# An attention stage's instruction orders by due time, with the gate's operand read in memory order

**Profiler page.** The page is one execution under the profiler, slowest core; times in us unless marked ns, Lnnn a source line. Parts: engine busy times, 40 slices in busy tenths (PEclk is TensorE's granted clock), DMA queues, the critical chain, the costliest instruction groups (busy, mean ns, idle before and its releaser), DMA issues.

```text
span 1893.6 us, 25568 instructions; the slowest of 8 cores (1871.5 to 1893.6 us)
## 1 busy us (share of the span) xinstructions
PE 1581.4 (84%) x7766; PEld 709.8 (37%) x7766; DVE 1072.0 (57%) x1965; ACT 880.9 (47%) x1263; POOL 510.4 (27%) x658
## 2 busy tenths in 40 slices
PE   1657668777897999998998777787798999999995
PEld 0333224343333344444443323343332444444442
DVE  6663576987443666565335256698745473242334
ACT  3634558877782432111124366687788340302123
POOL 4244604766221002222310320277621000000000
PEclk9888789999998999999999888899999999999997
DMA  9753705443549052323332840434332702323203
GB/s 181 220 145 103 95 7 109 89 95 57 105 92 185 19 112 45 67 62 73 69 87 106 181 87 5 110 82 89 64 74 67 160 3 45 67 38 74 45 1 134
DMA packets 95140, 163.14 MB, mean 86 GB/s; under 512 B 36784, under 2 KB 55856, under 8 KB 89248
## 3 DMA queue, kind: packets, MB, share of 16 engines
q0 software_dynamic: 37616, 76.11, 25.6%
q1 hardware_dynamic: 57392, 85.40, 14.2%
HBM read 195.55 MB, written 42.01 MB: 125 GB/s over the span
## 4 chain that ended last, share of the span: by engine, by line
PE 56%; DVE 18%; issue 9%; POOL 6%; DMA 5%; ACT 5%; SPq 0%; DVEq 0%; ACTq 0%; POOLq 0%
PE pp L1954 17%; PE pp L1930 16%; PE pp L1498 5%; PE pp L1519 5%; PE pp L1908 3%; DVE Qr L827 2%; PE pp L1245 2%; PE pp L1607 2%; DVE Xr L1708 2%; DVE Xr L1645 2%; PE pp L643 1%; DMA Ur<-wada 1%; DVE Xr L1629 1%; ACT Nr L637 1%; DMA ndk<-Xr 1%
## 5 line engine op out<-in xcount | busy, mean ns | idle before, releaser
L1532 ACT ACTIVATE Xr<-pp 128x1024 bf16<-128x1024 f32 x416 | 411.2, 1024 | 121.3 <-PE pp L1498 116.3
L1930 PE MATMUL pp<-Hr,Vr 128*128 128x512 bf16 x1536 | 341.0, 382 | 0.0
L1954 PE MATMUL pp<-Kr,Vr 128*128 128x512 bf16 x1536 | 338.0, 382 | 0.0
L1940 ACT ACTIVATE Vr<-pp 128x512 bf16<-128x512 f32 x192 | 114.5, 598 | 441.9 <-PE pp L1930 429.4
L1519 PE MATMUL pp<-Xr,Vr 128*128 128x512 bf16 (+1 forms) x896 | 258.8, 370 | 46.3 <-DVE Xr L1645 46.3
L1498 PE MATMUL pp<-Qr,Kr 128*128 128x512 bf16 (+1 forms) x896 | 254.5, 372 | 31.1 <-DVE Qr L1411 15.8
L1963 DVE SCALAR_TENSOR_TENSOR Xr<-pp,mod_sb,Xr 128x512 f32<-128x512 f32 x192 | 143.2, 750 | 160.6 <-PE pp L1954 159.4
L1930 PEld LDWEIGHTS pp<-Hr,Vr 128*128 128x128 bf16 x1536 | 150.9, 99 | 182.6 <-issue 5.9
L1954 PEld LDWEIGHTS pp<-Kr,Vr 128*128 128x128 bf16 x1536 | 150.9, 98 | 182.3 <-issue 4.6
L1946 DVE TENSOR_TENSOR Kr<-Vr 128x512 bf16<-128x512 bf16 x192 | 90.1, 477 | 192.7 <-ACT Vr L1940 192.6
L1245 PE MATMUL pp<-Hr,Xr 128*128 128x512 bf16 x480 | 135.0, 435 | 23.2 <-DVE Xr L1371 10.8
(11 more groups left out here) (215 smaller groups left out, 2018.7 us busy)
## 6 DMA issues: line engine op xcount, KB each, us to landing
Vr<-w POOLq DMA_DIRECT2D x32, 1024.0 KB, 10.7
Ur<-wada POOLq DMA_DIRECT2D x80, 256.0 KB, 4.3
Xr<-xT SPq DMA_DIRECT2D x4, 2048.0 KB, 15.2
Xr<-prm_dr SPq DMA_DIRECT2D x16, 512.0 KB, 3.9
Xr<-tab_dr SPq DMA_DIRECT2D x16, 384.0 KB, 4.5
xpark<-Xr SPq DMA_DIRECT2D x3, 2048.0 KB, 6.5
yT<-Xr SPq DMA_DIRECT2D x3, 2048.0 KB, 6.3
Xr<-win POOLq DMA_DIRECT2D x20, 256.0 KB, 6.7
```

What stands on the lines that cost most here:

```text
L1532: act.activation(out=pT[i % 3], in_=PP[i % 2][:, :], func=AF.Exp, scale=UNITS[u][1]["sc"]).then_inc(*a_ex.mark((l, i)))
L1930: ins = pe.matmul(bank(b), lhsT=W1V[n % 4][:, c, m0:m0 + 128], rhs=Ht[:, c, g * 512:(g + 1) * 512], start=(c == 0), stop=(c == 7))
L1940: act.activation(out=rl[n % 4], in_=bank(PBANK["w1", l, q, g, j]), func=AF.Relu).then_inc(*a_rl.mark((l, q, g, j)))
L1954: ins = pe.matmul(bank(b), lhsT=W2V[2 + j // 4][:, j % 4, f * 128:(f + 1) * 128], rhs=aT[:, j, g * 512:(g + 1) * 512], start=(j == 0), sto ...
```

**Old kernel.**

| what | value |
|---|---|
| time, median of 3 runs | 1894.13 us |
| the profiled execution's own time, span of its slowest core | 1894.65 us, 1893.6 us |
| spans of the 8 cores | 1871.5 to 1893.6 us |
| PE, DVE, ACT, POOL busy, share of the span | 84%, 57%, 47%, 27% |
| exponentials (L1532 ACT) | 416 of 1024 ns, 121.3 us idle before them |
| score products (L1498 PE), value products (L1519 PE) | 896 of 372 ns, 896 of 370 ns |
| second layer's exponentials, first and last start | 1191.3 and 1473.7 us |

**Computes.**

```python
def attend(q, k, v, scale):                      # per head
    s = jnp.einsum('bqhgd,bkhd->bhgqk', q * scale, k)
    return jnp.einsum('bhgqk,bkhd->bqhgd', jax.nn.softmax(s, axis=-1), v)

def diff_attention(q, k, v, p, lam_init):
    o1 = attend(q[..., 0, :], k[..., 0, :], v, scale)
    o2 = attend(q[..., 1, :], k[..., 1, :], v, scale)
    return rmsnorm(o1 - lam * o2, p['diff_subln_g']) * (1.0 - lam_init)

def ssm_mixer(u, h0_re, h0_im, p):
    ...                                          # scans in two directions give y
    g = jax.nn.gelu(y.reshape(b, t, SSM_WIDTH))
    z = g @ p['ssm_w_glu']
    return z[..., :SSM_WIDTH] * jax.nn.sigmoid(z[..., SSM_WIDTH:]), ...

def layer(x, mod, p, lam_init, ctx, angs):
    mix, st = token_mixers(h, p, lam_init, ctx, angs)   # concat(o_diff, o_gqa, o_ssm, o_mla) @ w_out
    x = x + g1 * mix
    return x + g2 * sq_relu_mlp(h2, p), st
```

**Patch.** The orders are found by another simulation. Each kind of work has a length until its result and a length for which it holds its engine (`KIND`). Each piece of side work gets a latest start, followed back from the end of the stage (235 us) and, for the copies out of PSUM, from the start of the next units at 1.12 us a step; an engine takes the ready piece with the earliest latest start, where it took the lowest class number. On TensorE, ready side work goes ahead of the steps; on ScalarE it alternates by a balance of time owed. VectorE is kept free when a unit is about to end.

A value product pair is emitted as two pieces, `pve` for the even head and `pvo` for the odd. In a unit's first step the odd one is emitted one step later. The even head's copy waits for the even product alone, by a new semaphore.

The gate's two products per operand read `ygT` in the order in which it lies in memory, so their result has the columns in another order; VectorE's two operations on it, `z2c` and `zout`, put them back in token order as they read PSUM.

```diff
+KIND = dict(
+    score=("pe", 0.59, 0.435), pve=("pe", 0.37, 0.218), pvo=("pe", 0.37, 0.218), S=("pe", 0.49, 0.33), y=("pe", 0.58, 0.41),
+    dsum=("pe", 0.38, 0.22), z2=("pe", 0.59, 0.44), z1=("pe", 0.59, 0.44), ada=("pe", 0.34, 0.2),
+    exp=("act", 1.02, 0.93), ral=("act", 0.63, 0.53), rae=("act", 0.63, 0.53), drl=("act", 0.7, 0.6), dre=("act", 0.64, 0.54),
+    ye=("act", 0.52, 0.42), yl=("act", 0.61, 0.51), yx=("act", 0.52, 0.42), ze=("act", 0.63, 0.53), zl=("act", 0.72, 0.62),
+    zx=("act", 0.63, 0.53),
+    ce=("dve", 1.4, 1.33), co=("dve", 1.4, 1.33), rr=("dve", 0.53, 0.46), rt=("dve", 0.7, 0.63), dif=("dve", 0.79, 0.72),
+    dsq=("dve", 0.8, 0.73), dout=("dve", 0.8, 0.73), dec=("dve", 0.9, 0.83), T=("dve", 1.08, 1.01), scan=("dve", 1.65, 1.58),
+    HT=("dve", 1.6, 1.53), ys=("dve", 0.54, 0.47), z2c=("dve", 0.69, 0.62), zout=("dve", 0.69, 0.62), adac=("dve", 0.21, 0.14),
+    un=("pool", 1.29, 1.29), W=("pool", 1.04, 1.04), HP=("pool", 2.0, 2.0), ysq=("pool", 0.95, 0.95), yw=("pool", 0.58, 0.58),
+    yz=("pool", 0.99, 0.99), yk=("pool", 1.17, 1.17), yg=("pool", 1.1, 1.1), adai=("pool", 0.57, 0.57), wo=("pool", 0.56, 0.56))
+SIGNAL, TILE_LANDS, PARAMS_LAND, YG_LANDS = 0.15, 4.6, 8.0, 20.0
+FREES = dict(S="T", y="ys", dsum="drl", z2="z2c", z1="zout", ada="adac")
+ODD_LATER = True
...
+    def put(name, *after):
+        work[name] = list(after)
 
     for u, (g, _, dst) in enumerate(UNITS):
-        pre = [("pv", LAST[u])]
-        if u >= 2:
-            pre += [("un", u - 2)] + ([("dif", u - 2)] if UNITS[u - 2][2][0] == "d" and UNITS[u - 2][2][2] == 1 else [])
-        put(("ce", u), "dve", 1.4, pre, 0)
-        put(("co", u), "dve", 1.4, [("ce", u)], 0)
-        if u in ON_ACT:
-            put(("ral", u), "act", 0.66, [("co", u)], 1)
-            put(("rae", u), "act", 0.64, [("ral", u)], 1)
-            end = [("rae", u)]
+        old = [("un", u - 2)] if u >= 2 else []
+        if u >= 2 and UNITS[u - 2][2][0] == "d" and UNITS[u - 2][2][2] == 1:
+            old += [("dif", u - 2)]
+        put(("ce", u), ("pve", LAST[u]), *old)
+        put(("co", u), ("ce", u), ("pvo", LAST[u]))
+        end = "rae" if u in ON_ACT else "rt"
+        put(("ral" if u in ON_ACT else "rr", u), ("co", u))
+        put((end, u), ("ral" if u in ON_ACT else "rr", u))
...
+def attention_orders(ada, stage=235.0, step=1.12, first=20.0, urgent=3.0):
+
+    work = attention_work(ada)
+    engine = {x: KIND[x[0]][0] for x in work}
+    landed = {("prm", 0): 14.0, ("prm", 1): 16.0, ("tile", 0): 2.0, ("tile", 1): 3.0}
+    never = 1e9
+
+    main, late = [("score", 0), ("score", 1)], []
+    for i, (u, k) in enumerate(STEPS):
+        main += [("score", i + 2)] if i + 2 < len(STEPS) else []
+        if k == 0 and ODD_LATER:
+            main += [("pve", i)]
+            late = [("pvo", i)]
         else:
...
+            main += late + [("pve", i), ("pvo", i)]
+            late = []
...
+    begins = {}
+    for i, (u, k) in enumerate(STEPS):
+        begins.setdefault(u, 5.0 + step * i)
+    latest = {}
+
+    def start_by(x):
+        todo = [x]
+        while todo:
+            y = todo[-1]
+            wait = [z for z, _ in feeds[y] if z not in latest]
+            if wait:
+                todo += wait
+                continue
+            todo.pop()
+            by = stage
+            if y[0] in ("ce", "co"):
+                by = begins.get(y[1] + (1 if y[0] == "ce" else 2), stage)
+            latest[y] = min([by] + [latest[z] - lag for z, lag in feeds[y]]) - KIND[y[0]][1]
+        return latest[x]
+
+    rank = {x: start_by(x) - (first if x[0] in ("ce", "co", "rr", "rt", "un", "dif", "dsq", "dsum", "drl", "dre", "dout") else 0.0)
+            for x in work}
+    left = {e: sorted((x for x in work if engine[x] == e), key=lambda x: rank[x]) for e in ("pe", "act", "dve", "pool")}
...
+    now = owed = 0.0
     while main or exps or any(left.values()):
         moved = False
-        for e in ("pe", "act", "dve", "pool"):
-            if free[e] > now:
+        begun = len(STEPS) - len(exps)
+        behind = now - 5.0 - step * begun if exps else 0.0
+        for e in left:
+            if free[e] > now + 1e-9:
                 continue
-            can = [x for x in left[e] if start_of(x) <= now and (e != "pe" or bank_free(x, now))]
-            pick = min(can, key=lambda x: (work[x][3], x[1], x)) if can else None
+            can = [x for x in left[e] if start_of(x) <= now + 1e-9 and (e != "pe" or bank_free(x) <= now + 1e-9)]
+            pick = can[0] if can else None
+            if e == "dve" and pick and pick[0] not in ("ce", "co") and exps:
+
+                i = next((i for i in sorted(LAST.values()) if ("pve", i) not in landed), None)
+                if i is not None:
+                    due = landed[("exp", i)] + 0.6 if ("exp", i) in landed else now + (i - begun + 1.0) * step
+                    if due > now - 0.3 and now + KIND[pick[0]][2] > due + 0.5:
+                        can = [x for x in can if now + KIND[x[0]][2] <= due + 0.5]
+                        pick = can[0] if can else None
             stream = main if e == "pe" else exps if e == "act" else []
             if stream:
-                ok = start_of(stream[0]) <= now
-                turn = stream[0][0] != "pv" and not aside[e]
-                if ok and not (pick and turn):
+                t = start_of(stream[0])
+                slack = rank[pick] + behind - now if pick else 0.0
+                if t <= now + 1e-9:
+                    if not pick or (e == "act" and owed > 0.0 and slack > urgent):
+                        pick = stream[0]
+                elif pick and e == "act" and t < never and t - now < KIND[pick[0]][2] - 0.1 and owed > 0.9 and slack > urgent:
                     pick = None
-                    x = stream.pop(0)
-                    ended[x] = free[e] = now + (0.43 if e == "pe" else 1.03)
-                    order[e].append(x)
-                    aside[e] = False
-                    moved = True
-            if pick:
+            if not pick:
+                continue
+            if pick in work:
                 left[e].remove(pick)
-                ended[pick] = free[e] = now + work[pick][1]
-                order[e].append(pick)
-                moved = True
-                if e in aside:
-                    aside[e] = True
+                if stream:
+                    owed += KIND[pick[0]][2] * (1.0 if e == "act" else -1.0)
+                owed = max(-1.5, min(1.5, owed))
                 if e == "pe":
                     bank = (FREES[pick[0]],) + (pick[1:2] if pick[0] == "y" else pick[1:])
+            else:
+                stream.pop(0)
+            landed[pick] = now + KIND[pick[0]][1]
+            free[e] = now + KIND[pick[0]][2]
+            order[e].append(pick)
+            moved = True
         if not moved:
-            now = min(t for t in [*free.values(), *[v + GAP for v in ended.values()], *[start_of(x) for x in left["pe"]]] if t > now)
-            assert now < never, "the orders cannot be met"
+            times = [*free.values(), *[v + SIGNAL for v in landed.values()], *[v for v in ready.values()], now + 0.25]
+            now = min(t for t in times if t > now + 1e-9)
+            assert now < 2000.0, "the orders cannot be met"
...
-    def pe_pv(l, i):
+    def pe_pv(l, i, e):
         u, k = STEPS[i]
         g, h, _ = UNITS[u]
         for w in sPE.new((a_ex, (l, i))):
             pe.wait_ge(*w)
-        at = 0
         nk = 12 if g < 2 else 2
         parts = keys_of(u, k)
         for j, (_, vt, qc) in enumerate(parts):
             n = qc.stop - qc.start
-            for e in range(2):
-                if k == 0 and j == 0:
-                    for w in sPE.new(*hold[obank(u, e)]):
-                        pe.wait_ge(*w)
-                ins = pe.matmul(bank(obank(u, e))[:, qc], lhsT=V4[:, vt, h["v"], 64 * e:64 * e + 128], rhs=pT[i % 3][:, at:at + n],
-                                start=(k == 0 and j == 0), stop=(g == 2 and j == 1) or (g < 2 and k == nk - 1),
-                                skip_group_check=True)
-                at += n
-        ins.then_inc(*pe_pv_c.mark((l, i)))
+            at = (2 * j + e) * n
+            if k == 0 and j == 0:
+                for w in sPE.new(*hold[obank(u, e)]):
+                    pe.wait_ge(*w)
+            ins = pe.matmul(bank(obank(u, e))[:, qc], lhsT=V4[:, vt, h["v"], 64 * e:64 * e + 128], rhs=pT[i % 3][:, at:at + n],
+                            start=(k == 0 and j == 0), stop=(g == 2 and j == 1) or (g < 2 and k == nk - 1),
+                            skip_group_check=True)
+        if e:
+            ins.then_inc(*pe_pv_c.mark((l, i)))
         if k == nk - 1:
-            for e in range(2):
-                hold[obank(u, e)] = [(v_un, (l, u, e))]
+            if e == 0:
+                ins.then_inc(*pe_even.mark((l, i)))
+            hold[obank(u, e)] = [(v_un, (l, u, e))]
...
```

(157 more changed lines are left out.)

**Forecast.** ScalarE's exponentials were taken to pace each attention stage; 12 + 10 + 10 = 32 us a layer, 64 in two, gave 1894 - 64 = 1830 us. Chances: 0.66 faster by over 2%, 0.26 within 2%, 0.08 slower; range ends not given.

**Effect.** New time over old: 0.9886, so faster.

The changed kernel takes 1873.95 us (median of 4 runs) where the kernel before took 1895.99 us: a ratio of 0.9886, 95% interval 0.987 to 0.9901. That is 22 us, not 64. Medians here take in slow runs, one for each of these two kernels, in which the cores of one die had a lower clock; the fast runs alone have medians of 1873.59 and 1894.13 us, and every ratio is of fast runs. The slowest core is now core 3, with a span of 1872.5 us.

A forecast was written before the change was run, and what follows sets the result against it.

The forecast's parts named there:

- the one from ScalarE's idle time to the kernel's time: Attention stage: exponentials set the pace, so ScalarE idle time won, 32 us a layer, shortens the kernel by 64 us.
- nothing outside the stages changes: Everything outside the two attention stages was put at no change, so 1894 - 64 = 1830 us.
- The odd product's delay: Value products wait 21.5 us a layer for VectorE's copies; this delay and the even head's copy together win 10.
- the early copy: Even head's copy need not wait for the odd; with the odd head's step of delay, 10 us a layer.
- The gate's operand: Gate's 24 strided products take 1030 ns each; memory order saves 16 us a layer, of which 12 were counted.
- VectorE's reordering: VectorE reorders the gate's columns instead, in the same number of elements; priced at nothing.
- The due times: Due times and measured lengths spread VectorE's work and put urgent copies first; 10 us of remaining idle time a layer.
- The prediction's way to a longer time: Side work overtakes scores and value products; late inputs stall TensorE, adding 40 us a layer: about 1910 us; slower 0.08.

**Why the prediction was wrong.**

The main cause: in each layer's attention stage, here taken from the first exponential to the MLP's first product, the stream of exponentials became as much shorter as was forecast, 62.6 us in two layers, but the stage did not end with it. The new orders moved the gate (24 products in 12 links between TensorE, ScalarE and VectorE, fed by the scan) from 210 to 262 us of the first layer's stage to 257 to 287, behind the last exponential, where with the new operand alone it stayed at 210 to 251; in the second layer they moved it from 209 to 259 to 232 to 262. The output projection stands behind the gate. So the time from the last exponential to the projection, the tail, grew by 20.0 and 8.5 us, and the projection of the second layer by 10.2 us, since a residual that it adds is fetched only after the gate. That gave back 38.8 of the 62.6 us.

Two runs show the gate in that place. With its products long again under the new orders (1028 ns), the first layer's tail grew from 32.7 to 43.0 us. With the latest starts of the scan, which feeds the gate, set 50 us earlier in the second layer alone, the tail and the projection there were back at 2.5 and 51.3 us (before the change 2.8 and 51.0), but the stream grew by 10.1 us, so that 8.6 us of the stage were won.

The step that failed is the one from ScalarE's idle time to the kernel's time. The prediction lets the stream of exponentials set the pace of the stage, counts every microsecond that the stream loses as one that the kernel loses (64 us), and puts all that follows at no change ("nothing outside the stages changes"). That was nearly true before, where the projection began 12.7 and 2.8 us after the last exponential; it did not ask whether the gate would still be through by then. The new simulation itself says that it would not: run for the first layer's 48 tiles, the changed kernel's `attention_orders` ends the last exponential at 235.6 us and the gate's products from 237.4 to 261.9, where the old one had 277.2 and 207.2 to 251.4.

That the streams met the forecast is in part luck. The odd product's delay made them 2.7 and 2.1 us shorter where 10 were priced together with the early copy, and in the first layer the new orders took 33 us off the stream with the gate's products as long as before: they moved the whole gate behind it, which no term counts.

- The gate's operand, read in memory order and priced at 12 us a layer: right. Alone, it took the product from 1030 to 378 ns and the streams 12.1 and 11.4 us down, and the kernel to 1870.7 us, which is all that the whole change won. VectorE's reordering was priced at nothing and cost nothing (692 ns before, 686 with the new operand alone). The Trainium skill says on the page "SBUF — State Buffer" (section "Door 1: The DMA port swizzle (why `[64,N]` ≈ `[32,N]`)") that SBUF is read in lines of 16 bytes and that every access to a new line pays. The old operand stepped 384 bytes (192 elements of 2 bytes) from one column to the next, and the 1030 against 378 ns agree with the direction of that rule.
- The odd head's value product a step later in a new unit, priced with the early copy of the even head at 10 us a layer: too high for the part that was tried. With the odd product put back, the products waited 18.0 instead of 7.6 us for copies in the first layer, yet the stages grew only by 3.4 and 3.1 us and the kernel by 6.7. Most of that wait of TensorE fell into slack. The early copy was not tried by itself.
- The due times, priced at 10 us a layer: as a gain of the kernel, wrong. Orders, early copy and odd product without the new operand took 1895.6 us, ratio 1.0003 to the kernel before, although the streams were 33 and 19 us shorter. Added to the new operand, the three together took 0.7 and 0.0 us off the stages (341.3 to 340.6, 325.9 to 325.9); due times and early copy without the odd product's delay made them 2.7 and 3.1 us longer (to 344.0 and 329.0), and the kernel took 1880.7 us instead of 1870.7. Part of the shorter stream was work moved, not saved: with the gate back inside the second layer's stream, the stream grew by 10.1 us.
- The prediction's way to a longer time, TensorE standing still at the head of its queue for a late input, was seen in a tail rather than in the stream: with the scan's latest starts 50 us earlier in both layers, four tiles of the conditioning products, fetched behind the stream, held the projection up, and the first layer's stage took 356.8 us instead of 340.6.

The clock is a smaller part of the price. In the tail of the first layer TensorE waited between the gate's links, and from 549 to 573 us the granted clock was 0.50, the level of 1.2 GHz; 20 of the gate's products fell there, with a median of 609 ns against 377 just before. At 0.23 us each that is an estimated 5 us of the 20.0 by which this tail grew, the gate's place being what put the products there. The MLP of the second layer took as long as before. What remains open is the best order of the first layer, where the gate and the 48 tiles compete: no run had both within the stream, so that the first layer's loss can be won back is not shown.

**What to carry to other kernels.**

Before idle time of the pacing engine is counted as a gain, list everything that the next stage waits for, and where each of these chains will end against the end of the stream; where the order is simulated, read it off the simulation; a scheduler with due times needs the true end of each chain as its due time, transfers that hang on it included. Try the parts of a change alone: here the short edit of one operand gave as much as all, and the new orders were worth something only in the second layer with the gate's chain put back inside the stream (a stage of 317.3 us against 325.9 with the operand alone).

**What the runs showed of the hardware.**

A product whose moving operand steps 384 bytes from column to column took 1030 ns where the same product in memory order took 378, while VectorE read PSUM with a step of 64 elements in the same time as in order (686 and 692 ns for 128x512). The product with the steps did not get longer at the lower clock: under the new orders, in a first-layer tail with a granted clock of 0.50 from 541 to 580 us, it took 1028 ns, against 1030 in the kernel before at 0.96. The product in memory order did: in the changed kernel's first-layer tail it took a median of 377 ns before 549 us and of 609 ns from 549 to 573 us, where the granted clock was 0.50 (1.2 GHz of the two levels of 1.2 and 2.4), after TensorE had been busy for 2.53 of the 8 us ahead.
